# Earlier attention of the last heads, plain float32 query pieces, and scaled copies on another engine in an eight-core streaming-encoder trunk

**Trace summary.** One profiled execution on the slowest core, in us unless ns is written; L12 is line 12 of the kernel. 1 busy time (PEld: TensorE's weight loads), 2 busy tenths in 40 slices (PEclk: granted clock), 3 DMA queues, 4 the chain that ended last, 5 costly groups with the idle time before them and its releaser, 6 DMA issues.

```text
span 1467.2 us, 12224 instructions; the slowest of 8 cores (1452.0 to 1467.2 us)
## 1 busy us (share of the span) xinstructions
PE 1152.6 (79%) x3972; PEld 568.4 (39%) x3972; DVE 849.9 (58%) x1546; ACT 428.0 (29%) x905; POOL 330.4 (23%) x306
## 2 busy tenths in 40 slices
PE   7899999999898777777877777777999475555555
PEld 5577777656543322323322222223544211111111
DVE  5767676446886666566554545445223874454545
ACT  6756667355331221221211111112241121111111
POOL 2201010000153221212212122234341252222230
PEclk9999999999999999999999999999999786777778
DMA  9996674579899999999999999999999999999997
GB/s 242 287 338 210 220 230 172 191 259 316 350 428 427 428 428 428 428 427 427 427 429 427 428 428 429 428 428 420 420 420 421 413 401 428 428 428 429 427 428 321
DMA packets 51551, 551.89 MB, mean 376 GB/s; under 512 B 6352, under 2 KB 6592, under 8 KB 9376
## 3 DMA queue, kind: packets, MB, share of 16 engines
q0 software_dynamic: 38352, 464.54, 75.8%
q1 hardware_dynamic: 13136, 86.58, 17.8%
HBM read 549.78 MB, written 1.31 MB: 376 GB/s over the span
## 4 chain that ended last, share of the span: by engine, by line
DMA 51%; PE 34%; DVE 7%; issue 5%; ACT 2%; POOL 0%; SPq 0%; POOLq 0%; DVEq 0%; ACTq 0%
DMA raw<-in_uv,idx 31%; DMA wide_h<-in_uv,idx 11%; PE ps L1385 7%; PE ps L522 5%; PE ps L524 5%; PE ps L523 5%; PE ps L510 4%; PE ps L1048 3%; DMA wide_h<-in_uv,lone 2%; DMA wide_w<-in_uv,lone 2%; DMA wide_w<-in_uv,idx 2%; DMA raw<-in_qkv 2%; PE ps L1037 2%; DVE raw L1340 1%; DVE wlo L464 1%
## 5 line engine op out<-in xcount | busy, mean ns | idle before, releaser
L1385 PE MATMUL ps<-raw,diag 128*128 128x512 f32 (+1 forms) x768 | 327.9, 687 | 144.7 <-ACT diag L1363 144.6
L1340 DVE CUSTOM_DVE_ANT_0 raw<-raw,xg 128x2048 f32<-128x2048 f32 x96 | 220.0, 2292 | 166.4 <-DMA raw<-in_uv,idx 166.4
L1385 PEld LDWEIGHTS ps<-raw,diag 128*128 128x128 f32 (+1 forms) x768 | 115.1, 186 | 355.6 <-ACT diag L1363 224.8
L1367 ACT ACTIVATE ga<-ua,rstd 128x1 f32<-128x1 f32 x192 | 56.5, 294 | 670.8 <-DVE ua L1340 670.8
L1385 PE MATMUL ps<-wide_h,diag 128*128 128x512 f32 (+1 forms) x384 | 162.7, 674 | 64.2 <-ACT diag L1363 59.6
L1385 PE MATMUL ps<-wide_w,diag 128*128 128x512 f32 (+1 forms) x384 | 159.1, 664 | 63.3 <-ACT diag L1363 62.4
L464 DVE TENSOR_TENSOR wlo<-raw,whi 128x1024 fp32r<-128x1024 f32 x128 | 155.8, 1222 | 90.3 <-ACT whi L457 88.0
L1308 POOL DMA_INDIRECT raw<-in_uv,idx x96 | 118.4, 1233 | 366.3 <-DVE ua L1340 161.6
L457 ACT ACTIVATE whi<-raw 128x1024 fp32r<-128x1024 f32 x128 | 133.5, 1056 | 90.5 <-PE ps L524 68.5
L522 PE MATMUL ps<-whi,hT 128*128 128x512 f32 x352 | 148.4, 422 | 10.6 <-DVE wlo L464 8.3
L1340 DVE CUSTOM_DVE_ANT_0 wide_w<-wide_w,xg 128x2048 f32<-128x2048 f32 x48 | 110.0, 2292 | 78.8 <-DMA wide_w<-in_uv,idx 78.8
(11 more groups left out here) (260 smaller groups left out, 1053.0 us busy)
## 6 DMA issues: line engine op xcount, KB each, us to landing
raw<-in_qkv SPq DMA_DIRECT2D x48, 1024.0 KB, 16.0
raw<-in_o SPq DMA_DIRECT2D x16, 1024.0 KB, 4.9
raw<-in_pq SPq DMA_DIRECT2D x16, 1024.0 KB, 9.3
bias_sb<-bias_rows POOLq DMA_DIRECT2D x32, 128.0 KB, 11.1
raw<-in_uv,idx POOLq DMA_INDIRECT x96
h<-in_x_window SPq DMA_DIRECT2D x4, 256.0 KB, 11.7
xf<-in_x_far SPq DMA_DIRECT2D x4, 256.0 KB, 12.2
g_row<-in_g_ffn POOLq DMA_DIRECT2D x1, 1024.0 KB, 6.5
```

The costliest lines, as they stand in the source:

```text
L1340: nc.vector.tensor_tensor_reduce(out=rows, in0=rows, in1=xg[:, :], scale=1.0, scalar=0.0, op0=ALU.mult, op1=ALU.add, accum_out=b["ua"][:, ...
L1367: nc.scalar.activation(b["ga"][:, k:k + 1], b["ua"][:, k:k + 1], ACT.Gelu_apprx_tanh, scale=rstd[:, norm:norm + 1]).then_inc(gelu_done, 1)
L1385: last = nc.tensor.matmul(to, peers[layer]["diag"][:, k % DIAGS, 0:width], place(unit)[:, q * NB:(q + 1) * NB], start=(k == 0), stop=(k == ...
```

**Starting point.**

| what | value |
|---|---|
| median of three runs | 1469.4 us |
| profiled execution, its own time | 1469.0 us |
| its span, slowest core (core 4) | 1467.2 us |
| spans of the eight cores | 1452.0 to 1467.2 us |
| mean granted TensorE clock of core 4 | 0.943 |
| PE, DVE, ACT, POOL busy | 1152.6, 849.9, 428.0, 330.4 us |
| data moved | 551.89 MB, mean 376 GB/s |

**Computes.**

```python
def trunk(x):
    h = x
    # layer 0
    q, k, v = split(rms_norm(h) @ w_qkv)          # 2048 x 6144, 16 heads with two maps each
    q, k = rms_norm(q) * HD ** -0.5, rms_norm(k)
    p = softmax(q @ k.T + rel_bias, masked by chunks)
    o = (p[:, 0] - lam * p[:, 1]) @ v             # differential attention
    h = h + rms_norm(o) * (1 - lam_init) @ w_o
    h = h + peer(rms_norm(h), layer=0)
    k_sh, v_sh = shared_kv(h)
    # layer 1
    h = h + sliding_window_attention(rms_norm(h), k_sh, v_sh)
    h = h + peer(rms_norm(h), layer=1)
    return h

def peer(x):                                      # product-key experts
    q = x @ w_query                               # 2048 x 2048, 8 heads x 2 halves
    sc = q @ sub_keys                             # 128 scores for each half
    s_top, i_top = top_k(sc, 16)
    cand = s_top[0][:, None] + s_top[1][None, :]
    s, experts = top_k(cand, 16)                  # 8 x 16 experts for a token
    a = gelu(sum(u[experts] * x))
    return sum(softmax(s) * a * v[experts])       # rows u and v of 16,384 experts
```

**Modification.** Five edits. The last quarter of the rows of three query groups (t below 3) is done with plain float32 matmuls, for which ScalarE writes an unsplit, scaled copy of the last quarter of the turned window tokens in a buffer that is otherwise empty at that time. The scores and the weighing of the last four heads, and the turn of the last quarter of their output, stand two slots earlier (the copy ahead of the third group's last part too), and the last key group is turned one slot and copied two slots earlier. The scaled copy of a finished pq0 group goes from VectorE to ScalarE, with semaphores of its own. The store of the second block of the output is issued by ScalarE's queue instead of SyncE's.

```diff
--- before.py
+++ after.py
@@ -68,6 +68,7 @@
 QUERY = tuple(QKV[g][0] == "q" for g in QK_GROUPS)
 V_GROUPS = tuple(g for g, (kind, _) in enumerate(QKV) if kind == "v")
 
+PLAIN_QUERY = tuple(g for g, (kind, t) in enumerate(QKV) if kind == "q" and t < 3)
 PLAIN = {"qkv": (), "o0": (0, 1), "pq0": (0, 1), "kv": (0, 1, 2, 3)}
 OWN_WEIGHTS = ("bq", "o1", "pq1")
 OWN_UNITS = D * D // (P * UNIT)
@@ -96,9 +97,9 @@
     return [(g, x) for g in groups for x in range(PIECES)]
 
 
-def plain(name, x):
-
-    return x // 2 in PLAIN[name]
+def plain(name, g, x):
+
+    return x // 2 in PLAIN[name] or name == "qkv" and g in PLAIN_QUERY and x // 2 == QUARTERS - 1
 
 
 def last_piece(name, g):
@@ -115,13 +116,13 @@
 
 O0_SLOT = len(QKV) * PIECES
 U3_SLOT = O0_SLOT + 3 * PIECES
-SCORES = (28, 32, 36, 40, 44, 49, 54, 59, 68, 73, 78, 83, 92, 95, 98, 101)
-WEIGHS = (44, 46, 48, 51, 68, 70, 72, 74, 92, 94, 96, 98, 103, 106, 109, 112)
+SCORES = (28, 32, 36, 40, 44, 49, 54, 59, 68, 73, 78, 83, 90, 93, 96, 99)
+WEIGHS = (44, 46, 48, 51, 68, 70, 72, 74, 92, 94, 96, 98, 101, 104, 107, 110)
 MASK, LEAST, EXPS, COMBINE, TURN, COPY = 2, 4, 5, 6, 7, 10
 OUT, SQUARE = 3, 4
 SUBLN_MEAN, SUBLN_ROOT, SUBLN_SCALE = 5, 6, 7
-O0_TURNS = (60, 83, 106, 120)
-O0_COPIES = (63, 86, 109, 121)
+O0_TURNS = (60, 83, 106, 118)
+O0_COPIES = (63, 86, 109, 119)
 
 
 def at(slots, slot):
@@ -148,7 +149,8 @@
 for _name, _n in WEIGHTS:
     PIECE0[_name], GROUP0[_name] = _piece, _group
     _piece += _n * PIECES
-    _group += _n
+    if _name != "pq0":
+        _group += _n
 for _name in QUEUED:
     for _i in range(GROUPS[_name] * PIECES // 2):
         _ring(_name, _i)
@@ -165,8 +167,8 @@
 
 SPLIT_NO, SPLIT_USED = {}, []
 for _name, _ in WEIGHTS:
-    for _n, (_, _x) in enumerate(pieces_order(_name)):
-        if not plain(_name, _x):
+    for _n, (_g, _x) in enumerate(pieces_order(_name)):
+        if not plain(_name, _g, _x):
             SPLIT_NO[_name, _n] = len(SPLIT_USED)
             SPLIT_USED.append(PIECE0[_name] + _n + 1)
 
@@ -228,7 +230,7 @@
 
 def steps_in_query(n):
 
-    each = [0 if m < FIRST_STEPS else STEPS_PER_PIECE[plain("pq0", m % PIECES) is False] for m in range(n + 1)]
+    each = [0 if m < FIRST_STEPS else STEPS_PER_PIECE[plain("pq0", m // PIECES, m % PIECES) is False] for m in range(n + 1)]
     return select_order(0)[sum(each[:-1]):sum(each)]
 
 
@@ -387,6 +389,7 @@
         sum1_ready, sum1_spread, ms1_ready, root1_ready, g_last_in = map(
             sem, ("sum1_ready", "sum1_spread", "ms1_ready", "root1_ready", "g_last_in"))
         pq1_taken = sem("pq1_taken")
+        window_plain, pq_inverse, pq_taken = map(sem, ("window_plain", "pq_inverse", "pq_taken"))
 
         pq_turned, pqT_ready, psc_done, sc_copied, diffs_ready, eg_ready, idx_ready = map(
             sem, ("pq_turned", "pqT_ready", "psc_done", "sc_copied", "diffs_ready", "eg_ready", "idx_ready"))
@@ -474,14 +477,14 @@
 
         def project_act(a, name, beside):
             for n, (g, x) in enumerate(pieces_order(name)):
-                if not plain(name, x) and not started(name, n):
+                if not plain(name, g, x) and not started(name, n):
                     split_hi(a, name, n)
                 beside(n, g, x)
 
         def project_dve(v, name, beside):
 
             for n, (g, x) in enumerate(pieces_order(name)):
-                if not plain(name, x) and not started(name, n):
+                if not plain(name, g, x) and not started(name, n):
                     split_lo(v, name, n)
                 beside(n, g, x)
 
@@ -501,7 +504,7 @@
                     free(g)
                 if x % 2 == 0:
                     operand(g, x // 2)
-                if plain(name, x):
+                if plain(name, g, x):
                     if x % 2 == 0:
                         wait_landed(pe, RING_AT[name, n // 2])
                     rows = piece_raw(name, n)
@@ -1175,7 +1178,7 @@
 
 
         def sub_turn_pe(pe, g):
-            pe.wait_ge(evac, GROUP0["pq0"] + g + 1)
+            pe.wait_ge(pq_taken, g + 1)
             if g >= 2:
                 pe.wait_ge(pqT_ready, g - 1)
             for x in range(4):
@@ -1200,12 +1203,14 @@
             a.wait_ge(psc_done, g + 1)
             nc.scalar.copy(peer0["sc"][:, 4 * g:4 * g + 4, :].rearrange("p x n -> p (x n)"), ps[:, 6 + g % 2, :]).then_inc(sc_copied, 1)
 
-        def query_take(v):
-            def take(g, bank):
-                if g >= 2:
-                    v.wait_ge(pq_turned, g - 1)
-                return nc.vector.tensor_scalar(peer0["pqr"][:, g % 2, :], ps[:, bank, :], rstd[:, N_PQ0:N_PQ0 + 1], None, ALU.mult)
-            return take
+        def query_take_act(a, g):
+            a.wait_ge(consumed, PIECE0["pq0"] + last_piece("pq0", g) + 1)
+            if g == 0:
+                a.wait_ge(pq_inverse, 1)
+            if g >= 2:
+                a.wait_ge(pq_turned, g - 1)
+            nc.scalar.activation(peer0["pqr"][:, g % 2, :], ps[:, first_bank("pq0", g), :], ACT.Copy,
+                                 scale=rstd[:, N_PQ0:N_PQ0 + 1]).then_inc(pq_taken, 1)
 
 
         def select_step(v, layer, head, step, mark, marked):
@@ -1375,7 +1380,7 @@
         def experts_pe(pe, layer):
             s0, n = SLOT0[layer], SLOTS[layer]
             if layer == 0:
-                pe.wait_ge(evac, GROUP0["pq0"] + GROUPS["pq0"])
+                pe.wait_ge(pq_taken, GROUPS["pq0"])
             for k in range(n):
                 unit = RING_AT[f"v{layer}", k]
                 pe.wait_ge(diag_ready, s0 + k + 1)
@@ -1392,6 +1397,11 @@
             v.wait_ge(v_done, SLOTS[0])
             nc.vector.tensor_tensor(quarter(h, q), quarter(h, q), ps[:, q, :], ALU.add).then_inc(h_ready, 1)
 
+        def store(eng, b):
+            eng.wait_ge(h_ready, QUARTERS + b + 1)
+            for g in range(COPIES):
+                eng.dma_start(quarter(d["out"], BLOCKS * g + b), quarter(h_own, b)[half(g)]).then_inc(stored, 16)
+
         def own_end(v):
             for b in range(BLOCKS):
                 v.wait_ge(*((v1_half, 1), (v_done, SLOT0[1] + SLOTS[1]))[b])
@@ -1419,10 +1429,7 @@
                 if by_queue(name):
                     wait_free(sp, unit)
                     sp.dma_start(place(unit), d[name][i]).then_inc(landing(unit), 16)
-            for b in range(BLOCKS):
-                sp.wait_ge(h_ready, QUARTERS + b + 1)
-                for g in range(COPIES):
-                    sp.dma_start(quarter(d["out"], BLOCKS * g + b), quarter(h_own, b)[half(g)]).then_inc(stored, 16)
+            store(sp, 0)
             sp.wait_ge(stored, 16 * COPIES * BLOCKS)
 
         @block.gpsimd
@@ -1482,6 +1489,12 @@
                 if slot in NEXT_TURNS:
                     turn_hi(a, S_WINDOW, WINDOW_TILE, NEXT_TURNS[slot])
                     turn_hi(a, S_FAR, FAR_TILE, NEXT_TURNS[slot])
+                if slot == PIECES - 1:
+                    a.wait_ge(ht_lo, lo_at(S_WINDOW, QUARTERS - 1))
+                    for x in range(4):
+                        last = nc.scalar.activation(bias1[:, KVH - 1, x, :], turned_bank(S_WINDOW, QUARTERS - 1)[:, x, :], ACT.Copy,
+                                                    scale=gain_at(S_WINDOW, KC - 4 + x))
+                    last.then_inc(window_plain, 1)
                 for n in NEXT_SQUARES.get(slot, ()):
                     square_act(a, (N_WINDOW, N_FAR)[n // QUARTERS], n % QUARTERS, (h, xf)[n // QUARTERS])
                 if slot == PIECES:
@@ -1495,7 +1508,7 @@
                     piece_square(a, QK_GROUPS.index(g - 1), (evac, g))
                 if x == 6 and g - 1 in QK_GROUPS:
                     piece_root(a, QK_GROUPS.index(g - 1))
-                if x == 3 and g - 2 in QK_GROUPS:
+                if g - 2 in QK_GROUPS and x == (3, 1)[g - 2 == QK_GROUPS[-1]]:
                     piece_out(a, QK_GROUPS.index(g - 2))
                 attend_act(a, slot)
 
@@ -1517,6 +1530,8 @@
                     turn_hi(a, S_PQ0, NEXT_TILE, 2 + n // 4)
                 if n == 6:
                     root_act(a, N_PQ0)
+                if g >= 1 and x == 0:
+                    query_take_act(a, g - 1)
                 if g >= 1 and x == 1:
                     sub_turn_act(a, g - 1)
                 if g >= 1 and x == 2:
@@ -1526,6 +1541,7 @@
                         gate_exp(a, 0, head)
 
             def query_end():
+                query_take_act(a, 3)
                 sub_turn_act(a, 3)
                 sub_scores_act(a, 3)
 
@@ -1573,6 +1589,7 @@
                 half_turn_act(a, part)
                 half_scores_act(a, part)
             experts_act(a, 1, N_PQ1)
+            store(a, 1)
 
         @block.vector
         def _(v):
@@ -1685,9 +1702,7 @@
                 if n == 5:
                     mean_dve(v, link, N_PQ0)
                 if n == 7:
-                    link(inverse_dve(v, N_PQ0))
-                if g >= 1 and x == 0:
-                    take_group(v, "pq0", g - 1, query_take(v))
```

(8 more changed lines are left out.)

**Effect.** About level: a run takes 0.30% less time than it did.

| | before | after |
|---|---|---|
| median of eight runs, us | 1469.3 | 1464.6 |
| ratio of the times | | 0.9970, 95% interval 0.9959 to 0.9981 |
| span of the profiled execution, slowest core, us | 1467.2 | 1462.4 |
| DVE busy on the page's core, us | 849.9 | 840.6 |
| ACT busy | 428.0 | 423.5 |

The kernel is faster by 4.4 us (ratio times the time before), with 2.8 to 6.0 us in the interval: within the predicted range, and about half of the forecast 8.5 us. Some executions of each kernel fall in a slower state, with a lower granted clock on one die; the medians in this document count them, the ratios and their intervals leave them out.

The account below looks back on a forecast made before the run. The prediction took the gathers of expert rows from about 378 us as the bound, so an earlier start counts. Its terms, 3.5 + 2 + 2.5 + 0.5 = 8.5 us, gave 1461 us, range 1454 to 1467.

Parts of the forecast that it names:

- the scaled copies: Query projection: with the scaled copy on ScalarE, DVE goes straight on to the steps before the first indices; 2.5 us.
- the plain pieces: Attention projection: twelve blocks become plain, at 0.43 us instead of 0.72 on PE; 3.5 us.
- the stores: The end of the kernel: two issuing queues instead of one for the output; some 0.5 us.
- the attention shift: Output projection: PE idles 2.04 us for hT's last quarter; turn and copy two pieces ahead of use give 2 us.
- the late weights: Attention projection: the first two groups with plain blocks run while weights still arrive at full DMA share; no time deducted.
- The rival: ScalarE, waiting for a group's last piece and copying more in the fill, holds PE up; 1473 us, no separate chance.
- the bound: From about 378 us expert-row gathers bind at 426 GB/s; what counts is how much earlier that stretch begins.

**Why the time fell by half of what was forecast.**

**The main cause of what was measured.** The kernel gathers expert rows from about 375 us on, and moves 403 to 430 GB/s in each slice from the twelfth to the last but one. What comes ahead of the first gather moves the end by its own length (with the scaled copies alone on ScalarE the first gather came 2.1 us earlier, and from there to the end the even cores took 1088.8 to 1089.5 us, before 1088.5 to 1089.4), and the whole change moved the first gather by 3.1 us on the average core (358.4 instead of 361.5 us behind the first split matmul). The largest piece of this, the same on every core, is the scaled copy of a finished query group that went from VectorE to ScalarE: from the start of the query projection to the first gather 33.8 us instead of 35.9. Made alone it took the time to 0.9977 of the kernel before (0.9958 to 0.9995). After the whole change the even cores, one of which was the slowest both times, took 1088.3 to 1091.1 us behind the first gather: nothing was won there, and one core lost 2.5 us. The rest is the plain pieces, 3 us on the core whose weights were least late (77.0 instead of 79.5 us to the first value group, and 132.3 instead of 132.8 to the third), less on the others, and 0.2 us at the end. In the mean of the eight cores of one profiled execution each, the plain pieces gave 1.7 us, the scaled copies 2.1, the stores 0.2, and the attention shift cost 0.7: together 3.3 us, where the timed runs gave 4.4 (2.8 to 6.0).

**The attention shift: forecast 2 us, measured none.** This is the step that failed. The prediction took TensorE's wait of 2.04 us for the last quarter of hT as the gain, since turn and copy now stand two pieces ahead of their use. That wait did vanish: turning the last quarter earlier does what the prediction said. What it left out is the next wait in line. The scores of the four heads stand two pieces earlier too, and the third of them now falls right behind the last value group. It needs the minimum of the head before (nmx), and that stood in VectorE's program behind the take of the value group, which waits for the group's last matmul. The chain of waits on core 4 after the change (start us, us, what):

```profile
276.93 0.04 DVE val L1653
276.96 0.63 issue
277.60 0.74 DVE val L1653
278.34 0.26 DVE xg L894
278.60 0.33 DVE s_sb L878
...
279.33 1.12 PE ps L767 x2
```

The group ends at 276.9. After four short matmuls TensorE has nothing to do from 277.3 until VectorE has made two scaled copies of val, one of xg and the two minima: 2.0 us idle, as long as the wait that was removed. With the shift alone the stretch from the third value group to the query projection took 111.5 us on five cores, 111.7 before, and 113.2 on the three that ran a part of it at half clock (the last section), and the kernel took 0.9988 of the time (0.9973 to 1.0003). With the shift alone and VectorE's take of the group one piece later, behind the minimum instead of ahead of it, the stretch took 109.2 to 109.3 us on all cores and the kernel 0.9965 (0.9941 to 0.9990). So the cause is shown: it is the order of two operations on VectorE, not the shift as such. The whole change with that order took 0.9951 (0.9925 to 0.9977) and, in another set of runs, 0.9956 (0.9939 to 0.9974), against 0.9970 (0.9959 to 0.9981) without. These intervals overlap, so the gain in time over the whole change is not resolved; the stretch in the traces is (109.3 us at most, against 111.5 at least).

**The plain pieces: forecast 3.5 us, for a wrong reason.** The prediction took the gain from TensorE itself. It priced a plain block at 0.43 us against 0.72 and had TensorE save 3.5 us over twelve blocks. But 0.43 us is one record, and a block is two of them. The trace of the kernel before has 64 records for the 32 plain blocks of the output projection (core 4; duration min/median/max in ns, first and last start):

```profile
L510 PE MATMUL ps<-raw,oT x64: 592/592/595, 281.9 to 315.2; 128*128 128x512 f32 x64
```

They start 0.43 us apart. A plain block takes TensorE 0.86 us, a split one 0.69, so by TensorE's own time twelve blocks cost 2 us more. The Trainium skill, FP8 and Floating Point Precision, "TensorE Precision Notes", says that true float32 takes four passes through the array; the trace agrees, with 0.86 us for a block against 0.23 for one float32r matmul, nearly four times. A gain showed nevertheless, because in the query groups TensorE waits for the splits: a piece occupies TensorE for 1.37 us and VectorE for 1.22, beside norms, means and takes. With the plain pieces alone the wait for wlo in the first two of these groups fell from 4.8 to 2.0 us on one core, and they took 13.6 and 13.5 us there instead of 15.5 and 14.8. These groups run in the fill (the first 80 us behind the first split matmul), though, where a core may still wait for its weights; in the run with the plain pieces alone ScalarE of one core waited 28.6 us for them between 50 and 110 us. As the slowest core sets the time, the part alone measured 0.9994 (0.9970 to 1.0017): its gain in time is not resolved. The prediction named the late weights and took nothing off for them.

**The scaled copies: forecast 2.5 us, measured 2.1.** The mechanism was right. VectorE waited 1.5 us (on core 6) for the last piece of the group and then copied for 0.75, ahead of the steps that give the first indices; both went. VectorE on core 6 before (start us, us, engine, line, operation, idle time just ahead):

```profile
365.76 0.28 DVE L1225 FIND_INDEX8 it<-st,sc 128x8 uint32<-128x128 f32 x1
367.51 0.75 DVE L1207 TENSOR_SCALAR pqr<-ps,rstd 128x512 f32<-128x512 f32 x1 [1.47 <-PE ps L524]
368.18 0.23 DVE L1239 TENSOR_SCALAR itf<-it,idle 128x32 f32<-128x32 uint32 x1
```

and after:

```profile
365.81 0.29 DVE L1230 FIND_INDEX8 it<-st,sc 128x8 uint32<-128x128 f32 x1
366.13 0.24 DVE L1244 TENSOR_SCALAR itf<-it,idle 128x32 f32<-128x32 uint32 x1
```

The prediction counted from the end of VectorE's last split. The two selection instructions that VectorE still did between that split and the wait were overlooked; they took 0.3 of the 0.4 us.

**The stores from two queues: forecast 0.5 us, measured 0.2.** From the last addition to the end it took 3.6 us instead of 3.8, mean of eight cores. On core 6 the second block's stores begin 0.03 us after the addition instead of 0.4, but took 2.6 us from issue to landing where SyncE's took 2.4. This part was not run alone.

**The rival.** ScalarE holding TensorE up was named as the strongest way to a slower kernel. It would show as a longer wait of TensorE for the splits, since the low part of a split needs ScalarE's high part first. In the query projection that wait fell instead, from 3.3 to 1.5 us (core 4, with the scaled copies alone and with the whole change), and TensorE waited 0.8 us for the last scaled copy from ScalarE, as it had for VectorE's. In the fill, where ScalarE's four copies take 1.1 us on core 6, the first group took 25.6 to 27.2 us, before 25.8 to 27.2: they cost nothing that can be seen.

**The number and the steps.** That the time lies within the predicted range bears out the bound (the length ahead of the first gather) and the scaled copies. It does not bear out the other two large terms: the plain blocks gained by a way that the prediction had not priced and lost a part of it on most cores to late weights, and the attention shift gained nothing. The range was wide enough to take in both misses; there the hit is luck.

**What to carry to other kernels.**

When work moves earlier in one engine's program, look at which neighbour it now stands next to on the engine that feeds it: here an operation that waits for the end of a group stood ahead of one that did not need it, and moving it behind took 2.2 us out of the stretch. Price an operation by all of its records (count them against the loop), and count an idle time as a gain only after asking what the next wait in line is. Where a transfer-bound stretch runs to the end, measure from a fixed point to its first transfer; that is sharper than the time of the kernel.

**What the runs showed of the hardware.**

Windows of the trace (stretch, length, busy us and instructions of PE, PEld, DVE, ACT, POOL, granted clock, DMA share, GB/s) show one thing that the times alone hide. An idle time of 2.0 us of TensorE was followed, on some cores, by a stretch at half clock. After the wait for nmx, core 6 ran at a granted clock of 0.50 (the 1.2 GHz level) where core 2 stayed at 1.00 (2.4 GHz) after the same idle time. Core 6, after the change:

```profile
270.00:279.00 9.00, 7.05 (x35) 5.76 (x34) 2.69 (x9) 0.00 (x0) 0.55 (x1) 1.00 0.42 142
...
280.00:282.00 2.00, 2.00 (x4) 0.94 (x3) 0.92 (x3) 0.41 (x4) 0.00 (x0) 0.50 0.51 201
```

Core 2, the same execution, where twice as many matmuls fit in the 2 us:

```profile
280.00:282.00 2.00, 2.00 (x8) 0.99 (x7) 0.92 (x3) 0.27 (x3) 0.00 (x0) 1.00 0.39 147
```

It costs 1.7 us (113.2 us from the third value group to the query projection instead of 111.5) and is seen before the change as well, on one core of eight, behind the old wait. Over the five profiled executions that have one of the two waits (before, the whole change, and the plain pieces, the attention shift and the scaled copies alone), 15 of 40 cores had the slow stretch; in the two that have neither (the shift with the later take, alone and in the whole change), none of 16. What decides it for a core, these runs do not show. The Trainium skill, TensorE: Matmul & The Clock Gate, "What's actually happening", says that a gate halves the array's clock by how busy it has been recently. By that, a wait can cost more than its own length, and these rows agree: 2.0 us idle cost 2.0 us, or 3.7 where the clock fell behind it.
